# The opening of a chain of matrix products on one core: first norm's weights moved behind the transposes, second tile of x loaded earlier

## The edit

The first norm's weights are not multiplied in before the transposes, where they vary along the free axis and need a broadcast; they are multiplied in when the transposed tile is read, where they are one number per partition and 128 x 8 numbers in all (gain0). Each half tile is then read by four operations of 128 columns on each of the two engines, where one of 512 stood. x's second tile is queued right behind group 0. ScalarE and VectorE finish both tiles' operands before group 1. TensorE multiplies both tiles by group 0 first and by group 1 then. The small constants' loads wait until group 1 has landed, and TensorE runs six matmuls on a constant tile, whose result is overwritten, at the start.

```diff
--- before.py
+++ after.py
@@ -101,7 +101,7 @@
         self.engine.wait_ge(self.semaphore, self.base + self.n)
 
 
-def build(nc, weights, x_in, gains, ident_in, rot_in, colmask_in, dist_in, decay_in, lam_in, bias_in, gate_w_in,
+def build(nc, weights, x_in, gains, gain0_in, ident_in, rot_in, colmask_in, dist_in, decay_in, lam_in, bias_in, gate_w_in,
           gate_b_in, conv_a_in, conv_ab_in, conv_b_in, out):
     with ExitStack() as ctx:
         base = nc.sbuf_base + (-nc.sbuf_base) % 32
@@ -136,6 +136,7 @@
         conv_ab = sb("conv_ab", [P, CH])
         conv_b = sb("conv_b", [P, CH, 3])
         gate_b = sb("gate_b", [P, CH, 2])
+        gain0 = sb("gain0", [P, KD])
         logit = sb("logit", [P, 2 * RH + CH])
         ls = [sb(f"ls{i}", [P, 2 * RH + CH]) for i in range(5)]
         lrate = sb("lrate", [P, CH])
@@ -165,6 +166,8 @@
         hT_lo = at("hT_lo", [P, FF // P, S], F32R, area + 22528)
         silu_g = at("silu_g", [P, T, 256], F32, area + 45056)
         prod = at("prod", [P, 2, T, 256], F32, area + 47104)
+
+        warm = at("warm", [P, P + 256], F32, area + 47104)
 
         nqT = [at(f"nqT{i}", [P, NH // 2, S], F32, area + 4096 * i) for i in range(2)]
         nkT = at("nkT", [P, NH // 2, S], F32, area + 8192)
@@ -227,6 +230,7 @@
         x_landed = [sem(f"x_landed{t}") for t in range(T)]
         ident_landed = sem("ident_landed")
         gain0_landed = sem("gain0_landed")
+        warm_set = sem("warm_set")
         gains_in = sem("gains_in")
         post_std = sem("post_std")
         pre_std = sem("pre_std")
@@ -289,14 +293,13 @@
         @block.sync
         def _(sp):
             sp.dma_start(x[:, 0, :], x_in[0:P, :]).then_inc(x_landed[0], 16)
-            sp.dma_start(gain_pre[:], gains[0:1, :].partition_broadcast(P)).then_inc(gain0_landed, 16)
             for g in range(RING):
                 if g == 0:
                     sp.dma_start(raw[:, 0, 0:GROUP // 2], weights[0][:, 0:GROUP // 2]).then_inc(half_landed, 16)
                     sp.dma_start(raw[:, 0, GROUP // 2:], weights[0][:, GROUP // 2:]).then_inc(landed[0], 16)
                 else:
                     sp.dma_start(raw[:, g, :], weights[g]).then_inc(landed[g], 16)
-                if g == 1:
+                if g == 0:
                     sp.dma_start(x[:, 1, :], x_in[P:2 * P, :]).then_inc(x_landed[1], 16)
             for g in range(RING, NG):
                 kind, n = RELEASE[g - RING]
@@ -323,6 +326,7 @@
                     pool.dma_start(gain_post[:], gains[post:post + 1, :].partition_broadcast(P)).then_inc(gains_in, 16)
                 pool.dma_start(gain_pre[:], gains[pre:pre + 1, :].partition_broadcast(P)).then_inc(gains_in, 16)
 
+            pool.wait_ge(landed[1], 16)
             for dst, src in ((colmask, colmask_in), (conv_a, conv_a_in), (conv_ab, conv_ab_in),
                              (conv_b, conv_b_in), (gate_b, gate_b_in), (rot, rot_in)):
                 pool.dma_start(dst[:], src).then_inc(consts_in, 16)
@@ -462,17 +466,27 @@
 
 
                 after = NEXT_GROUP[n]
+                def scaled_parts(t):
+
+                    for h in range(2):
+                        act.wait_ge(bank_full, 2 * t + h + 1)
+                        for c in range(4):
+                            k = 4 * h + c
+                            o = a.activation(xT_hi[:, k, t * P:(t + 1) * P], aux[:, 2 * t + h, c * P:(c + 1) * P],
+                                             ACT.Identity, bias=zero[:], scale=gain0[:, k:k + 1])
+                        o.then_inc(bank_hi, 1)
+
                 if n == 0:
                     second(0)
-                    parts(0)
                     act.wait_ge(half_landed, 16)
                     a.activation(w_hi[:, 0, 0:GROUP // 2], raw[:, 0, 0:GROUP // 2], ACT.Copy).then_inc(half_hi, 1)
+                    act.wait_ge(gain0_landed, 16)
+                    scaled_parts(0)
+                    second(1)
                     act.wait_ge(landed[0], 16)
                     a.activation(w_hi[:, 0, GROUP // 2:], raw[:, 0, GROUP // 2:], ACT.Copy).then_inc(hi_done, 1)
                     split[0] = 1
-                    round_to(2)
-                    second(1)
-                    parts(1)
+                    scaled_parts(1)
                     round_to(4)
                     return
                 round_to(after + 2)
@@ -493,6 +507,7 @@
 
             loads = [0]
             act.dma_start(ident[:], ident_in).then_inc(ident_landed, 16)
+            act.dma_start(gain0[:], gain0_in).then_inc(gain0_landed, 16)
             act.wait_ge(eps_set, 3)
             load_sqrt()
             norm(*NORMS[0])
@@ -838,31 +853,42 @@
                                 .then_inc(acc_free_dve[t], 1)
                         if t == 1:
                             low_to(after + 4)
-                    elif t == 0:
-                        dve.wait_ge(gain0_landed, 16)
                     dve.wait_ge(pre_std, 2 * n + t + 1)
                     step(v.reciprocal(rstd[:, 2 + t:3 + t], std[:, 2 + t:3 + t]))
                     for h in range(2):
                         part = slice(h * 512, (h + 1) * 512)
+                        if n == 0:
+                            v.tensor_scalar(tmp[:, t, part], x[:, t, part], rstd[:, 2 + t:3 + t], None, ALU.mult)\
+                                .then_inc(xn_ready, 1)
+                            continue
                         v.scalar_tensor_tensor(tmp[:, t, part], x[:, t, part], rstd[:, 2 + t:3 + t],
                                                gain_pre[:, part], ALU.mult, ALU.mult).then_inc(xn_ready, 1)
 
                     if n and t == 0:
                         low_to(after + 3)
-                    if n < 5:
+                    if n == 0:
+                        low_half(0, t)
+                        dve.wait_ge(gain0_landed, 16)
+                        for h in range(2):
+                            dve.wait_ge(bank_hi, 2 * t + h + 1)
+                            for c in range(4):
+                                k = 4 * h + c
+                                i = v.scalar_tensor_tensor(xT_lo[:, k, t * P:(t + 1) * P],
+                                                           aux[:, 2 * t + h, c * P:(c + 1) * P], gain0[:, k:k + 1],
+                                                           xT_hi[:, k, t * P:(t + 1) * P].bitcast(F32),
+                                                           ALU.mult, ALU.subtract)
+                            i.then_inc(bank_free, 1)
+                    elif n < 5:
                         for h in range(2):
                             cols = slice(t * P, (t + 1) * P)
                             take_lo(f"t{n}", 2 * t + h, xT_lo[:, 4 * h:4 * h + 4, cols],
                                     xT_hi[:, 4 * h:4 * h + 4, cols],
                                     aux[:, 2 * t + h].rearrange("p (c q) -> p c q", c=4))
-                    if n == 0 and t == 0:
-                        low_half(0, 0)
-                        low_half(0, 1)
-                        low_to(2)
                     if n == 0 and t == 1:
                         low_to(4)
 
 
+            v.memset(warm[:], 1.0).then_inc(warm_set, 1)
             norm(*NORMS[0])
             dve.wait_ge(consts_in, 16 * 8)
             step(v.tensor_scalar(ls[2][:], logit[:], -1.0, None, ALU.mult))
@@ -1261,19 +1287,49 @@
                 m.matmul(dst, hi[:, k, cols], w_lo[:, slot, w], start=False, stop=False)
                 return m.matmul(dst, lo[:, k, cols], w_hi[:, slot, w], start=False, stop=last)
 
+            def keep_warm(times):
+
+                for _ in range(times):
+                    m.matmul(acc[:, 1, 1, 0:256], warm[:, 0:P], warm[:, P:P + 256], start=True, stop=True)
+
+            def first_tile():
+
+                dst = acc[:, 0, 0]
+                two = [(k, slice(k * UNIT, (k + 1) * UNIT)) for k in range(2)]
+                pe.wait_ge(half_hi, 1)
+                pe.wait_ge(bank_hi, 1)
+                for k, w in two:
+                    m.matmul(dst, xT_hi[:, k, 0:P], w_hi[:, 0, w], start=k == 0, stop=False)
+                pe.wait_ge(half_lo, 1)
+                for k, w in two:
+                    m.matmul(dst, xT_hi[:, k, 0:P], w_lo[:, 0, w], start=False, stop=False)
+                pe.wait_ge(bank_free, 1)
+                for k, w in two:
+                    m.matmul(dst, xT_lo[:, k, 0:P], w_hi[:, 0, w], start=False, stop=False)
+                pe.wait_ge(lo_done, 1)
+                for k in (2, 3):
+                    product(dst, xT_hi, xT_lo, k, 0, 0, k, False, False)
+
+            def half_tile(g, t, half):
+
+                if t == 0:
+                    pe.wait_ge(lo_done, g + half + 1)
+                for unit in range(4):
+                    i = product(acc[:, t, 0], xT_hi, xT_lo, 4 * half + unit, t, g + half, unit,
+                                half == 0 and unit == 0, half == 1 and unit == 3)
+                if half:
+                    i.then_inc(acc_full[t], 1)
```

(39 more changed lines are left out.)

## The computation

```python
def _rms_norm(x, gain):
    xf = x.astype(jnp.float32)
    y = xf * lax.rsqrt(jnp.mean(xf * xf, axis=-1, keepdims=True) + RMS_EPS)
    return (y * gain.astype(jnp.float32)).astype(x.dtype)

def _swiglu(x, w_in, w_out):
    g, u = jnp.split(x @ w_in, 2, axis=-1)
    return (jax.nn.silu(g) * u) @ w_out
...
        h = _swiglu(_rms_norm(x, ffn1_pre_norm[l]), ffn1_w_in[l], ffn1_w_out[l])
        x = x + 0.5 * _rms_norm(h, ffn1_post_norm[l])
...
```

## Baseline

| what | before |
|---|---|
| time, median of 3 (lowest to highest) | 935.99 us (935.94 to 937.35) |
| the profiled execution's own time | 935.36 us |
| its span | 933.6 us |
| TensorE busy (PE) | 903.1 us, 97% |
| VectorE busy (DVE) | 564.6 us, 60% |
| ScalarE busy (ACT) | 450.1 us, 48% |
| PE's first of 40 slices (23.3 us) | 4 tenths |

### One profiled run, no edit

How to read it: one execution, slowest core, us unless ns; L and a number is a source line. 1 busy time by engine, 2 the same in 40 slices (tenths; PEclk the granted TensorE clock), 3 DMA queues, 4 the chain that set the end, 5 groups by cost and what they waited for, 6 DMA issues and landing times.

```text
span 933.6 us, 10282 instructions
## 1 busy us (share of the span) xinstructions
PE 903.1 (97%) x4160; PEld 747.7 (80%) x4160; DVE 564.6 (60%) x624; ACT 450.1 (48%) x541; POOL 81.0 (9%) x107
## 2 busy tenths in 40 slices
PE   4999999999999999999999999999999799999997
PEld 3888888878888888887888888878887588888885
DVE  4755554566766556658555553654949956666663
ACT  5644444454533446536544443534877454444441
POOL 3000000003232200000000000000361200000000
PEclk9999999999999999999999999999999899999998
DMA  9644445547544524454545544556344246555421
GB/s 343 246 181 181 180 180 218 187 180 259 185 147 165 193 101 180 168 192 177 215 184 191 182 180 180 190 218 234 125 145 150 111 158 236 191 192 193 181 91 45
DMA packets 25694, 169.32 MB, mean 181 GB/s; under 512 B 3392, under 2 KB 3568, under 8 KB 6448
## 3 DMA queue, kind: packets, MB, share of 16 engines
q1 hardware_dynamic: 22752, 159.92, 46.4%
q0 software_dynamic: 2752, 8.69, 2.9%
q10 hardware_dynamic: 144, 0.07, 0.0%
HBM read 167.61 MB, written 1.05 MB: 181 GB/s over the span
## 4 chain that ended last, share of the span: by engine, by line
PE 90%; DVE 3%; ACT 3%; DMA 2%; issue 2%; SPq 0%; DVEq 0%; ACTq 0%
PE acc L1260 27%; PE acc L1262 27%; PE acc L1261 26%; DMA raw<-weights 2%; PE aux L1559 1%; PE aux L1380 1%; ACT w_hi L420 1%; DVE w_lo L785 1%; PE aux L1262 1%; PE aux L1261 1%; PE aux L1260 1%; PE aux L1421 1%; PE aux L1471 1%; PE aux L1313 1%; PE aux L1438 1%
## 5 line engine op out<-in xcount | busy, mean ns | idle before, releaser
L785 DVE TENSOR_TENSOR w_lo<-raw,w_hi 128x2048 fp32r<-128x2048 f32 x148 | 337.0, 2305 | 137.5 <-ACT w_hi L420 137.5
L1260 PE MATMUL acc<-w_hi,xT_hi 128*128 128x512 f32 x880 | 351.1, 399 | 5.6 <-DVE w_lo L801 3.0
L1262 PE MATMUL acc<-w_hi,xT_lo 128*128 128x512 f32 x880 | 344.2, 391 | 0.0
L1261 PE MATMUL acc<-w_lo,xT_hi 128*128 128x512 f32 x880 | 343.4, 390 | 0.0
L420 ACT ACTIVATE w_hi<-raw 128x2048 fp32r<-128x2048 f32 x149 | 280.1, 1913 | 40.9 <-DMA raw<-weights 40.7
L1260 PEld LDWEIGHTS acc<-w_hi,xT_hi 128*128 128x128 f32 x880 | 165.9, 188 | 39.7 <-issue 7.4
L1262 PEld LDWEIGHTS acc<-w_hi,xT_lo 128*128 128x128 f32 x880 | 165.6, 188 | 35.5
L1261 PEld LDWEIGHTS acc<-w_lo,xT_hi 128*128 128x128 f32 x880 | 166.1, 189 | 32.8
L513 ACT ACTIVATE silu_g<-acc 128x256 f32<-128x256 f32 x44 | 16.9, 383 | 126.3 <-PE acc L1262 125.7
L1260 PE MATMUL acc<-w_hi,hT_hi 128*128 128x512 f32 x176 | 68.9, 391 | 0.0
L1262 PE MATMUL acc<-w_hi,hT_lo 128*128 128x512 f32 x176 | 68.5, 389 | 0.0
(11 more groups left out here) (175 smaller groups left out, 759.2 us busy)
## 6 DMA issues: line engine op xcount, KB each, us to landing
raw<-weights SPq DMA_DIRECT2D x149, 1024.0 KB, 4.8
gain_pre<-gains POOLq DMA_DIRECT2D x5, 512.0 KB, 4.8
bias_raw<-bias_in POOLq DMA_DIRECT2D x32, 64.0 KB, 3.6
gain_post<-gains POOLq DMA_DIRECT2D x3, 512.0 KB, 4.3
gate_w<-gate_w_in POOLq DMA_DIRECT2D x1, 1536.0 KB, 9.0
x<-x_in SPq DMA_DIRECT2D x2, 512.0 KB, 8.2
raw<-weights SPq DMA_DIRECT2D x2, 512.0 KB, 7.9
out<-tmp SPq DMA_DIRECT2D x4, 256.0 KB, 2.0
```

Source lines behind the costliest of these rows:

```text
L785: v.tensor_tensor(w_lo[:, slot], raw[:, slot], w_hi[:, slot].bitcast(F32), ALU.subtract)\
L1260: m.matmul(dst, hi[:, k, cols], w_hi[:, slot, w], start=first, stop=False)
L1261: m.matmul(dst, hi[:, k, cols], w_lo[:, slot, w], start=False, stop=False)
L1262: return m.matmul(dst, lo[:, k, cols], w_hi[:, slot, w], start=False, stop=last)
```

## Forecast, written ahead of the run

TensorE bounds the kernel (97% busy) except in its opening. Group 1 low at 23.1 plus 72 x 0.227 = 16.4 and small gaps ends the opening near 39.6 against 40.09, about 0.5 us gained: 935.5 us, range 933.9 to 937.2.

## Timing with the edit

About level: a run takes 0.24% more time than it did.

| | before | changed |
|---|---|---|
| median (lowest to highest), 18 runs each | 936.00 us (934.47 to 937.35) | 938.15 us (936.94 to 941.23) |
| span of the profiled execution | 933.6 us | 936.0 us |
| its own time | 935.36 us | 937.81 us |
| TensorE busy | 903.1 us | 909.8 us |

The ratio is 1.0024, 95% interval 1.0017 to 1.0032: the change made the kernel slower by 2.15 us, and the forecast was 0.5 us faster.

What follows compares the result with a forecast made beforehand.

Steps and rivals of the forecast that it cites:

- Early start of the norm: Opening: VectorE no longer waits until 7.12 for the broadcast weights and could scale the first tile about 0.9 us earlier.
- The small operations: Opening: four 128-wide copies replace one 512-wide, about 0.28 us apiece, so 1.1 us for a half tile instead of 0.6.
- Group 1's low part: Opening: ready at 18.76 before the change, expected at 23.1 after both tiles' operands; TensorE's last matmuls follow from there.
- break-even: Opening: group 1's low part ready at 23.7 instead of the expected 23.1 would leave neither gain nor loss.
- 84 and 72 "units": TensorE's remaining work in the first two column blocks: 84 from 21.00 before; 72 from 23.1 changed, at 0.227 us each.
- The step that failed: the clock: Opening: the clock decides the sign; first products at 1.2 GHz would lengthen the chain by 1.6 us.
- The fillers at the start: Start of the opening: the six filler matmuls were to finish well before the transposes start.

## Looking back

### Why the prediction was wrong

The forecast was 935.5 us, 0.5 us faster, with 933.9 to 937.2 as its range; the kernel took 938.15 us against 936.00, outside the range and on the other side.

**The main cause.** Two losses of similar size outweigh what the change gains. First, the order: ScalarE and VectorE finish both tiles' operands before they split group 1, and TensorE, which could multiply the first tile by group 1 meanwhile, waits. With that order undone and all else of the change kept the ratio to the kernel before was 0.9998 and not 1.0024 (935.26 us beside 935.33 on one chip, 938.15 beside 936.00 on the other). Second, the clock: the opening then has three idle stretches of TensorE (1.6, 2.0 and 2.4 us), and the granted clock falls from 2.4 to 1.2 GHz among them, so that matmuls stand 0.43 us apart instead of 0.23. With filler matmuls in those stretches, and the order as changed, the ratio was 1.0004 (935.92 us). With both cures it was 0.9964 (932.26 us). Filled kernels with the new and the old order differ by 3.66 us at the opening's end (40.58 and 36.92) and by 0.40% in their ratios; their counts of added fillers differ (21 and 11), so not every tenth of that is the order's. Of the parts of the change that were run alone, the gain is the place of the weights: by itself it brought 933.80 us, 0.15% faster, with an opening 2.31 us shorter.

**Early start of the norm: right.** The forecast had VectorE start 0.9 us earlier than 7.12, as the broadcast load of the weights goes. It started at 5.97, 1.15 earlier.

**The small operations: undersized.** Eight 128-wide copies of ScalarE were priced at 0.28 us each, from a row of 128-wide operations that take no weights; they took 2.89 us for eight, 0.36 each. This added 0.6 us for each tile. It helps to explain why the change was no gain even with the clock up: with the idle stretches filled group 1's low part was ready at 23.84 us and not at the forecast's 23.1, and the opening ended at 40.58, not 39.6. One such copy lasts 0.468 us (median of 16) and overlaps the next; the operations of the row priced from last 0.277. The Trainium skill's "ScalarE: Activation LUTs" page, section "What ACT_TABLE_LOAD costs", says that each per-partition operand adds about 93 ns; the copy has two, the weights and a tile of zeros as bias, and the trace agrees with 0.19 us more.

**Group 1's low part: nearly right, but not what TensorE waited for.** The forecast let TensorE begin group 1 when its low part was ready, at 23.1 us, with break-even at 23.7. The low part was ready near 23.4 in the first trace (VectorE's three groups took 6.70 us from 21.21) and near 25.2 in the second (from 22.98). TensorE began group 1 at 23.87 and at 26.52 without having idled, as it was still busy with the second tile's product with group 0 at the low level. The 72 matmuls behind it took the rest, so these two times carry the whole of the openings' ends, 40.22 and 43.05. Only with the idle stretches filled did the low part set the pace: ready at 23.84, TensorE 0.60 us idle before it. The 1.8 us between the low parts of the two traces are TensorE's too: group 0's last two units took 2.93 us and not 1.65, and the second tile's first four transposes 0.87 and not about 0.45. (The forecast's 84 and 72 "units" are matmuls; its sums use them as such.)

**The step that failed: the clock.** The forecast's sum runs at 2.4 GHz throughout, with the low level as a condition beside it: 1.6 us if the first products run at 1.2 GHz. Falls of the clock behind them stand in no term of it. It asked whether the clock would have risen in time, and not whether a clock that had risen would fall again. The kernel before has one rise in the opening, at 17.3 us in its first unbroken run, and no low matmuls there behind it. The changed kernel lost the clock in the opening in both traces: from 9.3 to 12.7 and from 19.5 to 22.9 in one, from 9.7 to 26.7 without a break in the other, where the opening ended at 43.05, 2.96 us later than before. After such a fall not only group 0's units pay but also the second tile's product with group 0, nine of its twelve matmuls at 0.43 us in the first trace and all twelve in the second, which stands at the head of the queue when group 1 is ready. With the stretches filled the clock stayed up, the opening ended at 40.58 and the ratio fell from 1.0024 to 1.0004. The Trainium skill's "TensorE: Matmul & The Clock Gate", Part 1, says that the window by which the clock is gated does not restart with the kernel, so the moment of a change varies between runs. That the moment varies is so here, the rise behind the first fall at 12.7 us in one trace and at 26.7 in the other; of the window itself no run here shows anything.

**The fillers at the start: wrong in size, not the cause.** The forecast said that the six filler matmuls would end well before the first transposes. They appear as twelve instructions and took 5.08 us, to 6.41, 0.39 before the transposes, and the transposes of the first tile ran right behind them in 1.06 us instead of 1.94. They bought a fast start, which the idle stretches then gave away. Without them the kernel took 936.68 us, ratio 1.0019, still slower than before; whether they harm at all is open, as 936.68 lies under 938.15, but the two ratios' intervals, 1.0010 to 1.0027 and 1.0017 to 1.0032, overlap.

**A wrong trail.** The first trace had its opening only 0.13 us later than before, and 2.7 us lost in the fourth norm, where a late weight group let TensorE idle 1.9 us and the clock fell from 630 to 634. The same kernel's second trace has the clock at full rate there and nearly the whole loss in the opening (2.96 us of 3.2 in the span). One execution's trace had put the loss in the wrong place, while the median of 18 runs had already the right size.

**What stays open.** Which of the three idle stretches matters most was not tried, nor how often each pattern of falls comes; the claim that the median's loss lies in the opening rests on two traces and on the run with the stretches filled. The earlier load of x's second tile and the later loads of the constants were never undone alone. And an earlier opening is not kept in full: with the weights' place alone the kernel was 2.64 us ahead at the fourth norm's second tile (634.57 and 637.21) but 1.56 at ScalarE's copies of transposes near 755 us (753.35 and 754.91). Between them TensorE waits 6.7 us for VectorE's low part of a transposed operand, where the kernel before waits 6.1, and the clock falls in both (0.63 from 735 to 740, and 0.66 from 740 to 745 before). Why less is kept was not tried.

### What to carry to other kernels

When an opening is rearranged so that TensorE starts earlier but waits in between, price its clock as well as its waits: on one chip and with the same order of groups, a run of products that began at 13.33 us and never stopped (the weights' place alone, 933.80 us) beat one that began at 9.52 and stopped (all but the new order, 935.26). The early start pays once its idle stretches are filled: 932.26 us, ratio 0.9964. Before two engines that feed TensorE are given a new order, list what TensorE could do meanwhile: the operand of the second tile can wait while the first tile has a ready group. And where a small loss is to be placed, take a second trace, since one execution's falls of the clock can hide 3 us in one stage and show 2.7 in another.

### What the runs showed of the hardware

In the changed kernel the clock rose at 5.9 us, in the last of the fillers (by their distances: PEclk reads 1.00 up to the first fall in a trace, whatever the level), and fell at 9.3, after TensorE had idled from 7.9; in another execution it fell at 9.7 and stayed at its lower level for 17 us, though TensorE was busy 3.57 of the 4 us from 14 to 18. In the kernel before, an idle stretch of 1.5 us (to 19.68) behind a dense run brought no fall. A matmul of 256 columns in float32 is two instructions in the trace, 0.43 us apart at the low level, so a filler of that form costs 0.85 us there and about 0.43 once the clock is up (ten instructions in 2.16 us). An operation of ScalarE over 128 columns with weights and bias per partition took 0.36 us each in a row of eight (each lasts 0.47 and overlaps the next), so that four of them took 1.52 us where one of 512 columns without took 0.60.
